# Value and gate halves of a gating input as seven block products, with token sums shared by two stages

**Profiler page.** One profiled execution on the slowest core, in us unless ns is written; L12 is line 12 of the kernel. 1 busy time (PEld: TensorE's weight loads), 2 busy tenths in 40 slices (PEclk: granted clock), 3 DMA queues, 4 the chain that ended last, 5 costly groups with the idle time before them and its releaser, 6 DMA issues.

```text
span 877.5 us, 13644 instructions
## 1 busy us (share of the span) xinstructions
PE 869.7 (99%) x5372; PEld 785.3 (90%) x5372; DVE 654.6 (75%) x833; ACT 431.2 (49%) x655; POOL 91.8 (10%) x104
## 2 busy tenths in 40 slices
PE   9999999999999999999999999999999999999997
PEld 7998889999999999988888888899999999988885
DVE  6685668898677687765456465999888888789977
ACT  6655434565444454532235232455554455467555
POOL 0112111011111110024100054000000000000001
PEclk9999999999999999999999999999999999999999
DMA  9968998889899993572121122213222332366522
GB/s 344 369 238 276 324 213 227 237 260 248 259 239 259 279 216 107 190 308 100 74 96 50 47 93 100 96 53 140 96 96 96 108 130 85 113 237 238 192 97 96
DMA packets 29759, 154.09 MB, mean 176 GB/s; under 512 B 3136, under 2 KB 3264, under 8 KB 17472
## 3 DMA queue, kind: packets, MB, share of 16 engines
q1 hardware_dynamic: 19024, 106.57, 33.5%
q0 software_dynamic: 8944, 35.65, 18.4%
q10 hardware_dynamic: 1744, 11.22, 3.2%
HBM read 147.14 MB, written 40.37 MB: 214 GB/s over the span
## 4 chain that ended last, share of the span: by engine, by line
PE 93%; DVE 3%; ACT 1%; issue 1%; DMA 1%; POOL 0%; SPq 0%; POOLq 0%; DVEq 0%; ACTq 0%
PE psum L1774 30%; PE psum L1775 30%; PE psum L1776 30%; DMA pack<-first 1%; ACT blk L527 0%; PE psum L1826 0%; PE psum L2063 0%; PE psum L2190 0%; DVE blk L1099 0%; DVE psum L1715 0%; DVE fol L1099 0%; PE psum L1839 0%; PE psum L1842 0%; PE psum L1845 0%; DVE outb L1761 0%
## 5 line engine op out<-in xcount | busy, mean ns | idle before, releaser
L1774 PE MATMUL psum<-th,w7h 128*128 128x256 f32 x504 | 142.8, 283 | 0.0
L1775 PE MATMUL psum<-tl,w7h 128*128 128x256 f32 x504 | 142.6, 283 | 0.0
L1776 PE MATMUL psum<-th,w7l 128*128 128x256 f32 x504 | 142.6, 283 | 0.0
L1099 DVE TENSOR_TENSOR wl<-raw,wh 128x2048 fp32r<-128x2048 f32 (+1 forms) x40 | 80.3, 2018 | 41.2 <-ACT wh L527 41.1
L1774 PEld LDWEIGHTS psum<-th,w7h 128*128 128x128 f32 x504 | 96.7, 192 | 0.1
L1775 PEld LDWEIGHTS psum<-tl,w7h 128*128 128x128 f32 x504 | 96.8, 192 | 0.0
L1776 PEld LDWEIGHTS psum<-th,w7l 128*128 128x128 f32 x504 | 96.8, 192 | 0.0
L527 ACT ACTIVATE blk<-raw 128x1024 fp32r<-128x1024 f32 (+1 forms) x38 | 46.4, 1235 | 58.8 <-PE psum L1776 36.5
L527 ACT ACTIVATE wh<-raw 128x2048 fp32r<-128x2048 f32 (+1 forms) x40 | 65.5, 1652 | 15.8 <-PE psum L1776 13.8
L1774 PE MATMUL psum<-gth,blk 128*128 128x256 f32 x256 | 72.6, 283 | 0.2 <-ACT gsnap L527 0.2
L1775 PE MATMUL psum<-gtl,blk 128*128 128x256 f32 x256 | 72.4, 283 | 0.0
(11 more groups left out here) (296 smaller groups left out, 2356.7 us busy)
## 6 DMA issues: line engine op xcount, KB each, us to landing
raw<-weights SPq DMA_DIRECT2D x63, 1024.0 KB, 4.8
fo_sums<-fo POOLq DMA_DIRECT2D x10, 1024.0 KB, 7.2
fo_sums<-fo POOLq DMA_DIRECT2D x10, 768.0 KB, 10.9
sums<-w_sums SPq DMA_DIRECT2D x5, 1024.0 KB, 7.8
fo_sums<-fo_sums POOLq DMA_DIRECT2D x10, 512.0 KB, 13.1
raw<-fo_sums SPq DMA_DIRECT2D x10, 512.0 KB, 4.7
more<-fo_sums SPq DMA_DIRECT2D x10, 512.0 KB, 5.0
raw<-weights SPq DMA_DIRECT2D x5, 768.0 KB, 6.7
```

The costliest lines, as they stand in the source:

```text
L1099: return V.tensor_tensor(dst, v, f32(hi), ALU.subtract)
L1774: nc.tensor.matmul(dst, lh, rh, start=start, stop=False, **kw)
L1775: nc.tensor.matmul(dst, lh, rl, start=False, stop=False, **kw)
L1776: return nc.tensor.matmul(dst, ll, rh, start=False, stop=stop, **kw)
```

**Starting point.**

| What | Value |
|---|---|
| median of 3 runs | 879.22 us (879.1 to 879.29) |
| span of the profiled execution | 877.5 us |
| TensorE busy (PE) | 869.7 us, 99% |
| VectorE busy (DVE) | 654.6 us, 75% |
| ScalarE busy (ACT) | 431.2 us, 49% |
| GpSimd busy (POOL) | 91.8 us, 10% |
| chain that ended last | PE 93%, DVE 3%, ACT 1%, issue 1%, DMA 1% |

**Reference program.**

```python
def chunked_spatial_gating(z, ln_g, ln_b, ws, bs):
    u, v = jnp.split(z, 2, axis=-1)
    v = layernorm(v, ln_g, ln_b)
    ...
    mixed = jnp.einsum('gij,bcjgd->bcigd', w, v) + bs.T.astype(v.dtype)[None, None, :, :, None]
    return u * mixed.reshape(nb, s, A_WIDTH)

def short_gated_conv(z, w_conv):
    gb, gc, xin = jnp.split(z, 3, axis=-1)
    y = gc * xin
    ...
    return gb * y

def mixer_block(...):
    h = rmsnorm(x, g_mix)
    proj = h @ w_in
    za, zb, zc, zg = jnp.split(proj, IN_SPLITS, axis=-1)
    ya = chunked_spatial_gating(jax.nn.gelu(za, approximate=False), a_ln_g, a_ln_b, a_ws, a_bs) @ w_branch_a
    ...
```

**Modification.** With the input cut by features (two halves of 512) and by tokens (two halves of 256), and the weights cut by features and by value or gate, the 2 x 2 block product is formed from seven block products of 256 tokens by 512 features by 512 columns. Four weight sums are formed on VectorE in SBUF (`a11 + a21`, `a21 + a22`, `a11 + a22`, and the last added onto `A12`'s panel). The four token sums are those of the next stage, formed earlier, and their splits serve both. Partial results are copied out of PSUM by ScalarE (`hold`) and added into other banks by VectorE (`add_held`). The gate half comes out negated, and its Gelu has scale -1. GC's panels move between the block products, the mixing moves between the two XI panels, and the attention values and keys are stored in two steps. On GpSimd the reciprocal roots are taken in two pairs among the accumulating transfers. The counters are partly merged and renamed.

```diff
-            tm_pair(SV0, (0, 1, 2, 3), h_pair, sv_tile, before=sv_bank_free)
-            tm_pair(SU0, (4, 5, 6, 7), h_pair, su_tile, before=lambda t: pe.wait_ge(*((xs_ready, KT) if t == 2 else (vl_ready, 4))))
-            for n in range(2):
-                fm_panel(GC0 + n, h_hi, h_lo, first_tile, [(sv_gelu, 2 * n + t + 1) for t in range(2)])
+            pe.wait_ge(kl_ready, 2)
+            value_product(0, *of_panel(A11), plain(0, 0), start=True, done=panel_done)
+            pe.wait_ge(vl_ready, 2)
+            value_product(6, *of_panel(A12), plain(4, 0), start=True, done=panel_done)
+            fm_panel(GC[0], h_hi, h_lo, first_tile, [(vl_ready, 4)] * 2, first=4)
+            pe.wait_ge(kl_ready, 4)
+            pe.wait_ge(gtl_ready, 1)
+            value_product(2, s1h, s1l, ((sums_lo, 1), (sums_lo, 2)), summed(0), start=True, done=value_part)
+            fm_panel(GC[1], h_hi, h_lo, first_tile, [(gelu_ready, t + 1) for t in range(2)], first=6)
+            pe.wait_ge(value_held, 4)
+            value_product(2, wh[:, 0, :], wl[:, 0, :], ((sums_lo, 3), (sums_lo, 4)), plain(4, Q), done=value_part)
+            pe.wait_ge(value_held, 2)
+            pe.wait_ge(gtl_ready, 2)
+            value_product(0, wh[:, 1, :], wl[:, 1, :], ((sums_lo, 5), (sums_lo, 6)), summed(2), done=value_part)
+            pe.wait_ge(value_held, 6)
+            pe.wait_ge(gtl_ready, 3)
+            value_product(0, *of_panel(S3), summed(1), done=panel_done)
+            pe.wait_ge(gc_ready, 4)
+            pe.wait_ge(gtl_ready, 4)
+            value_product(6, *of_panel(A22), summed(3), start=True, done=panel_done)
+            fm_panel(XI0, h_hi, h_lo, first_tile, [(gelu_ready, TT + t + 1) for t in range(2)])
             pe.wait_ge(svl_ready, TT)
             pe.wait_ge(wsl_ready, 1)
...
-            for n in range(2):
-                fm_panel(XI0 + n, h_hi, h_lo, first_tile, [(gc_ready, 2 * n + t + 1) for t in range(2)])
+            fm_panel(XI0 + 1, h_hi, h_lo, first_tile, [(gelu_ready, 2 + t + 1) for t in range(2)])
```

VectorE, the new order from the first value products to the second XI panel (`halves_lo`, `t_lo` and `split_lo_halves` form low parts of a weight sum, a token quarter and a panel):

```diff
+            for m in range(2):
+                add_held(m, (panel_done, A12 + 1), 0, p1_snap, 6)
+            k_lo(3)
+            dve.wait_ge(pair_here, 32)
+            V.tensor_tensor(a11[:], a11[:], a21[:], ALU.add).then_inc(sums_formed, 1)
+            dve.wait_ge(sums_formed, 1)
+            V.tensor_tensor(a21[:], a21[:], a22[:], ALU.add).then_inc(sums_formed, 1)
...
+            V.tensor_tensor(b11, b11, b12, ALU.subtract).then_inc(sums_formed, 1)
+            centre(0)
+            dve.wait_ge(sums_formed, 2)
+            halves_lo(s1l, a21, s1h, sums_hi, 0, sums_lo)
+            dve.wait_ge(v_kept, 32)
+            t_lo(0, 0, 0)
+            centre(1)
+            dve.wait_ge(sums_formed, 3)
+            V.tensor_tensor(b12, b22, b12, ALU.subtract).then_inc(sums_formed, 1)
...
+            V.scalar_tensor_tensor(out=b22, in0=b11, scalar=-1.0, in1=b22, op0=ALU.mult, op1=ALU.subtract).then_inc(sums_formed, 1)
...
+            lo(wsl[:], wsr[:], wsh[:]).then_inc(wsl_ready, 1)
+            split_lo_halves(GC[1])
+            dve.wait_ge(sums_lo, 2)
+            V.tensor_tensor(a21[:], a11[:], a22[:], ALU.add).then_inc(sums_formed, 1)
+            dve.wait_ge(sums_formed, 6)
+            V.tensor_tensor(raw[:, 1, :], raw[:, 1, :], a21[:], ALU.add).then_inc(sums_formed, 1)
+            variance(0)
+            variance(1)
...
+            halves_lo(wl[:, 0, :], raw[:, 1, :], wh[:, 0, :], sums_hi, 2, sums_lo)
+            t_lo(1, 2, 3)
...
+            normed(0)
+            normed(1)
+            t_lo(2, 1, 1)
...
+            normed_lo(0)
+            halves_lo(wl[:, 1, :], a21, wh[:, 1, :], sums_hi, 4, sums_lo)
+            normed_lo(1)
+            split_lo_halves(S3)
+            t_lo(3, 3, 2)
+            for m in range(2):
+                add_held(m, (value_part, 4), 4, u_snap, 2)
+            split_lo_halves(A22)
+            centre(2)
+            centre(3)
...
+            for m in range(2):
+                add_held(m, (panel_done, S3 + 1), 2, p5_snap, 0)
+            split_lo(XI0)
...
+            variance(2)
+            variance(3)
+            for m in range(2):
+                add_held(m, (panel_done, A22 + 1), 6, u_snap, 6)
```

ScalarE around the last block products, and GpSimd:

```diff
+            split_hi_halves(S3)
+            t_hi(3, 3, 2, 8)
+            for m in range(2):
+                hold(m, (value_part, 4), u_snap, 0)
+            split_hi_halves(A22)
+            v_gelu(2, 2)
+            v_gelu(3, 3)
+            act.wait_ge(value_out, 4)
+            for m in range(2):
+                hold(m, (panel_done, S3 + 1), u_snap, 0)
+            v_square(2)
+            v_square(3)
+            split_hi(XI0)
+            u_gelu(2, 0)
+            u_gelu(3, 1)
...
-            pool.wait_ge(lo_ready, SV0 + 2)
+            pool.wait_ge(lo_ready, GC[0] + 1)
             together(("copy", 0))
             together(("s1", 0), ("s3", 0))
-            for t in range(TT):
-                pool.wait_ge(var_ready, t + 3)
-                rsqrt(small(RS + t), small(VR + t), 1).then_inc(rstd_ready, 1)
...
+            roots(0)
             together(("s2", 0), ("copy", 1))
             together(("s4", 0), ("s1", 1))
+            roots(2)
             together(("s3", 1))
             together(("s2", 1), ("copy", 2))
             together(("s4", 1), ("s1", 2))
-            pool.wait_ge(mixed, 4)
+            pool.wait_ge(gmlp_bank, 4)
```

More of the change, by code:

```diff
@@ L59 @@
 K0 = V0 + 4
[L60 to L63, removed]
+A11 = K0 + 4
+A12 = A11 + 1
+GC = (A12 + 1, A12 + 2)
+S3 = GC[1] + 1
+A22 = S3 + 1
+XI0 = A22 + 1
 PC0 = XI0 + 2
@@ L129, in build @@
     rstd_x = at("rstd_x", 202, [S])
+    a11 = at("a11", 160, [PANEL])
+    a21 = at("a21", 128, [PANEL])
+    a22 = at("a22", 136, [PANEL])
+    s1h = at("s1h", 176, [PANEL], F32R)
+    s1l = at("s1l", 184, [PANEL], F32R)
+    kht = at("kht", 144, [KT, M], F32R)
+    klt = at("klt", 152, [KT, M], F32R)
+    gcv = at("gcv", 152, [BT, S])
+    p1_snap = at("p1_snap", 176, [2, S])
+    p5_snap = at("p5_snap", 200, [2, S])
+    u_snap = at("u_snap", 144, [2, S])
     memt = at("memt", 192, [MT, D])
@@ L322, in out_bank, with raw_of @@
             return bank[((4, 6), (5, 7), (2, 0), (3, 1))[t][half]]
+        def raw_of(n):
+            return {A11: a11, S3: a11, A22: a22, GC[1]: raw[:, 0, :]}.get(n, raw[:, n % SLOTS, :])
+        quarter = lambda q: X[:, q // 2 * 4:q // 2 * 4 + 4, q % 2 * Q:(q % 2 + 1) * Q]
         def pack_part(i):
@@ L367, in load_sums @@
                 sp.dma_start(sums[:, i % 2].rearrange("p b k f -> p (b k f)"), w_sums[i].rearrange("p b f -> p (b f)")).then_inc(sums_here[i % 2], 16)
-            for n in range(K0 + 2, PC0):
-                load(n)
+            load(K0 + 2)
+            load(K0 + 3)
+            sp.dma_start(a11[:], weights[A11 - 2]).then_inc(own_here, 16)
+            sp.wait_ge(lo_ready, K0 + 3)
+            sp.dma_start(raw[:, 0, :], weights[GC[0] - 2]).then_inc(landed[0], 16)
+            load(A12)
+            sp.wait_ge(panel_done, K0 + 4)
+            sp.dma_start(a21[:], weights[S3 - 2]).then_inc(pair_here, 16)
+            sp.dma_start(a22[:], weights[A22 - 2]).then_inc(pair_here, 16)
+            sp.wait_ge(lo_ready, GC[0] + 1)
+            sp.dma_start(raw[:, 0, :], weights[GC[1] - 2]).then_inc(own_here, 16)
+            sp.wait_ge(lo_ready, GC[1] + 1)
+            sp.dma_start(raw[:, 0, :], weights[XI0 - 2]).then_inc(landed[0], 16)
+            sp.wait_ge(sums_lo, 4)
+            sp.dma_start(raw[:, 1, :], weights[XI0 - 1]).then_inc(landed[1], 16)
             load(PC0)
@@ L610, in _, with hold, t_hi, v_gelu @@
             h_hi(6)
+            split_hi_halves(A12)
+            h_hi(7)
+            v_hi(1)
+            def hold(m, done, dst, src):
+                act.wait_ge(*done)
+                copy(dst[:, m, :], bank[src + m][:]).then_inc(value_held, 1)
+            def t_hi(i, which, q, made):
+                act.wait_ge(sums_formed, made)
+                copy(gth[:, which], quarter(q)).then_inc(gth_ready, 1)
+            def v_gelu(t, b):
+                act.wait_ge(value_out, t + 1)
+                nc.scalar.activation(vg[:, t, :], bank[b][:], ACT.Gelu, accum_out=small(SU + t)).then_inc(gelu_ready, 1)
@@ new lines, in v_square, with v_normed_hi, u_gelu @@
+            def v_square(t):
+                act.wait_ge(sv_centred, t + 1)
+                nc.scalar.activation(svh[:, t, :], vg[:, t, :], ACT.Square, accum_out=small(SS + t)).then_inc(sv_squared, 1)
+            def v_normed_hi(t):
+                act.wait_ge(sv_normed, t + 1)
+                copy(svh[:, t, :], vg[:, t, :]).then_inc(svh_ready, 1)
+            def u_gelu(t, b):
+                act.wait_ge(value_out, t + 3 if t >= 2 else t + 7)
+                nc.scalar.activation(ug[:, t, :], bank[b][:], ACT.Gelu, scale=-1.0).then_inc(gelu_ready, 1)
@@ L611, in _, with gc_keep @@
+            def gc_keep(n):
+                for t in range(2):
```

(192 more changed lines are left out.)

172 lines of the change are left out of this document (92 added, 80 removed).

**After the run.** Slower: a run takes 0.62% more time than it did.

The kernel with the change takes 884.51 us (884.38 to 885.72, 5 runs) against 879.22 us: a ratio of 1.0062 with a 95% interval of [1.0051, 1.0073]. It is 5.3 us slower.

A forecast was written before the change was run, and what follows sets the result against it. TensorE was taken to bound the changed stretch: 5.4 us saved by the dropped product, less waits of about 3.8 us, leaves a gain of 1.6 us, so 877.6 us, with a range of 874.4 to 881.2 us.

The forecast's parts named there:

- One block product less saves 5.4 us: On TensorE, 75 to 125 us: one of eight block products dropped, 24 matrix instructions at 0.223 us, 5.4 us saved.
- The wait ahead of the third block product: During the first gate-conv panel (10.7 us) VectorE has about 12.0 us of work, so a wait of 1.0 to 1.3 us.
- The other waits: 0.5 us before the second gate-conv panel, 1.2 us for copying banks 0 and 1, about 0.9 us for the next panel's split.
- The strongest way to a slower time: GpSimd's transfers, ending near 170 us, delay the last sums past their use; with VectorE late, waits reach 7 us, time 881.

**Why the prediction was wrong.**

The prediction said 877.6 us, 1.6 us faster; measured were 884.51 us, 5.3 us slower. The cause is that three transfers land late: the store of the split attention values, the store of the split attention keys, and the load of the layer norm's bias. The change reuses the stores' memory early, and moves the load late. With these three waits taken away, and the work and its order left as they are, the kernel took 878.34 us, 6.2 us less and 0.9 us under the kernel before. TensorE loses 10.7 us in the stage where the prediction had 3.8; less the 5.4 us of the product that is gone, that is the 5.3 us.

- *One block product less saves 5.4 us.* Right: the trace has 24 instructions less, and at the measured spacing of their starts, 0.227 us, these are 5.4 us. The prediction's 0.223 us divides a window by a count that includes instructions cut by the window's edges; here it makes no difference.
- *The wait ahead of the third block product is 1.0 to 1.3 us, since VectorE's chain in the first gate-conv panel takes 12.0 us.* This step failed: the term was put at VectorE's work alone and left out the store that must land first. The chain was on time: its weight sum was split at 75.6 us, when TensorE came. But the next split, of a token quarter, goes into the memory of the attention values, and VectorE stood another 5.0 us until their store had landed, 14.8 us after its issue. TensorE lost 6.1 us there, and 1.6 us more because its granted clock was 0.50 when it went on. The prediction added up VectorE's instructions and never looked at the two semaphores in the diff that wait for stores, though the diff shows one of them (`v_kept`) right ahead of that split. With the stores reading other tiles this wait cost 1.1 us, as forecast.
- *The other waits: 0.5 us ahead of the second gate-conv panel, 1.2 us ahead of the product that goes on in two copied banks, 0.9 us ahead of the first panel of the convolution's input.* With the transfers' waits away they measured 0.4, 1.4 and 1.4 us: the mechanisms were right, the last was mis-sized. With the first, TensorE lost 4.5 us in place of the forecast 3.8, so that 1.0 us of the 5.4 us is left on TensorE, and 0.9 us in the time.
- *The strongest way to a slower time: GpSimd's transfers end too late for the next stage.* This did not happen. The last sums ended at about 176.8 us in place of 170.1, and after 125 us TensorE has no wait of over 0.2 us, as before. The transfers did harm in another way: they made the others late. Started after the values' store, they let that store land in 9.2 us in place of 14.8 (but the bias, loaded behind them, came later still, and that kernel took 889.78 us).

How long a store takes could be read before the change was made. In the kernel before, the four stores landed 8.8 to 22.9 us after their issue, the last at 100.5 us, and the split into `gtl` started at 125.05 us, so nothing stood for them:

```profile
kv_store<-vl ACTq DMA_DIRECT2D x1, 1024.0 KB, 22.9
```

```profile
125.05 4.62 DVE L1099 TENSOR_TENSOR gtl<-X,gth 128x1024 fp32r<-128x1024 f32 x4
```

The change asks for that memory at 75.6 us, 9.8 us after the last of the values' stores was issued.

The three waits do not add up; they run beside each other. With only the keys' store freed the kernel took 884.75 us, with only the values' store freed 885.92 us (the keys' store then held ScalarE for 12.9 us, and with it the fourth and fifth product), and with both freed 885.32 us (the bias, loaded behind GpSimd's transfers, then held VectorE for 4.9 us and TensorE for 4.5). So the bias alone is enough for the whole loss; that each store is, too, is read from the traces of the two kernels with one store freed, where VectorE never stands for the bias. Only the last removal shows the gain. Why the kernel with both stores freed is no faster than that with all three waits is seen in its trace: the loss moves to the fifth product and brings the half clock with it.

The Trainium skill, page "DMA: Bandwidth & Descriptors", section "Issuing engines are not separate DMA queues", says that transfers started by ScalarE, SyncE or GpSimd run on the same 16 DMA engines and interleave. The trace agrees: a 1 MB store from ScalarE's queue took 14.8 us with GpSimd's transfers beside it and 9.2 us without.

**What to carry to other kernels.**

A tile that is stored to memory and then reused is busy until the store has landed, which took 8.8 to 22.9 us from the issue in the kernels before and after: when a change moves the reuse forward, look up the store's time from issue to landing under the load of that stretch, and put it into the sum beside the engines' work. A load of 256 KB that the change moved behind larger transfers of the same queue landed here about when they did (96.7 against about 95 us), so load such a tile early and give it room of its own. When taking away one wait does not move the time, look for the next one in the same trace before giving up the theory: waits beside each other can, as here, show nothing until the last is gone.

**What the runs showed of the hardware.**

A 1 MB store from ScalarE's queue took from 7.1 us (`vh`, first of four, with GpSimd's transfers held back; 12.4 us with them beside it) to 22.9 us (`vl`, last of four in the kernel before) to land, and the 256 KB load of the bias 5.8 us in the kernel before and 16.1 us right behind two of GpSimd's transfers. After the wait of 6.0 us TensorE's granted clock was 0.50 (1.2 GHz), and the wait cost 1.6 us more than it lasted; in the kernel with both stores freed a wait of 4.5 us cost 2.2 us more. Where only the keys' store and the bias were waited for, the clock was 0.50 from 97.5 to 100.5 us, shortly after a wait of 2.65 us, and this cost 1.6 us; the waits of 1.2 us left it at 1.00.
